# Decoder layer on eight cores: scores of two steps made together, value products in 32-column tiles, filler pieces dealt out anew

### What is the reference?

```python
proj = einsum('bsd,de->bse', x, w_in)
b_c, c_c, h_c, z_c, q, k, v, z_a = split(proj, 8, axis=-1)
...
z = einsum('bhqd,bhkd->bhqk', q / 8, k)
neg_log_keep = where(strict, softplus(z), 0.0)
after = cumsum(neg_log_keep, axis=3, reverse=True) - neg_log_keep
w = where(strict, exp(log_sigmoid(z) - after), 0.0)
o = einsum('bhqk,bhkd->bhqd', w, v)
...
x = layer_norm(2 ** 0.25 * x + einsum('bse,ed->bsd', mix, w_out))
```

### What was edited?

Value products take a quarter of the array's columns each (32) and so twice as many matmuls, the shape of the sums that come right before them. Even steps make no scores; odd step n makes those of n + 1 and n + 2. ScalarE and VectorE take their softplus operations in pairs in odd steps, and HALF_PIECES is new: an even step has 1 piece ahead of its sums and 5 to 12 behind, an odd step mostly 4 ahead and 8 to 20 behind.

```diff
-HALF_PIECES = [3, 12, 2, 7, 5, 12, 1, 11, 3, 11, 4, 6, 9, 8, 12, 10, 4, 11, 4, 6, 7, 4, 4, 16, 7, 10, 3, 16, 7, 6, 6, 9, 0, 9, 2, 10, 2, 5, 7, 10, 2, 8, 2, 6, 1, 11, 0, 1]
+HALF_PIECES = [1, 7, 4, 12, 1, 8, 4, 16, 1, 7, 4, 12, 1, 12, 7, 19, 1, 7, 4, 13, 1, 9, 4, 17, 1, 11, 4, 20, 1, 8, 7, 12, 1, 6, 4, 10, 1, 7, 4, 12, 1, 5, 4, 8, 1, 11, 0, 1]
...
+def scored_in(n):
+    return [m for m in (n + 1, n + 2) if m < NS] if n % 2 == 1 else []
...
     # values(n), TensorE
-                        for parity in range(2):
-                            cols = slice(pair * PART + parity * HEAD_DIM, pair * PART + (parity + 1) * HEAD_DIM)
-                            last = mm(seen(o_acc[head_rows(parity), :], n)[:, at, :], a[:, b // SUB, b % SUB, cols],
+                        for quarter in range(PART // QUAD):
+                            parity, dims = quarter // 2, slice(quarter * QUAD, (quarter + 1) * QUAD)
+                            cols = slice(pair * PART + dims.start, pair * PART + dims.stop)
+                            last = mm(seen(o_acc[dims, :], n)[:, at, :], a[:, b // SUB, b % SUB, cols],
                                       seen_by(c[:, n % 2, :], n, parity)[:, at, :],
...
     # step n, TensorE
                 if n >= 1:
                     values(n - 1)
-                if n + 2 < NS:
-                    scores(n + 2)
+                for m in scored_in(n):
+                    scores(m)
                 for u, piece in FILLS[2 * n + 1]:
                     unit_piece(u, piece)
...
     # step n, ScalarE
                 background(point(n, 1))
-                if n + 1 < NS:
+                if n % 2 == 0:
                     softplus_high(n + 1)
+                for m in scored_in(n):
+                    softplus_exp(m)
                 background(point(n, 2))
-                if n + 2 < NS:
-                    softplus_exp(n + 2)
+                for m in scored_in(n):
+                    softplus_ln(m)
                 background(point(n, 3))
-                if n + 2 < NS:
-                    softplus_ln(n + 2)
+                if n % 2 == 1 and n + 1 < NS:
+                    softplus_high(n + 1)
...
     # step n, VectorE
                 background(point(n, 0))
-                if n + 1 < NS:
+                if n % 2 == 0:
                     add_carry(n + 1)
                 background(point(n, 1))
-                if n + 2 < NS:
-                    hide_future(n + 2)
-                    clamp(n + 2)
+                for m in scored_in(n):
+                    hide_future(m)
+                    clamp(m)
+                if n % 2 == 0:
+                    softplus_low(n + 1)
                 background(point(n, 2))
-                if n + 1 < NS:
+                for m in scored_in(n):
+                    softplus_guard(m)
+                    if m == n + 1:
+                        add_carry(m)
+                background(point(n, 3))
+                if n % 2 == 1 and n + 1 < NS:
                     softplus_low(n + 1)
-                background(point(n, 3))
-                if n + 2 < NS:
-                    softplus_guard(n + 2)
```

More of the change, by code:

```diff
@@ L188 @@
     if _unit[0] == "k":
-        assert HALF_OF_END[_u] <= 2 * (step_of(_unit[1] // HP, SUB * _unit[2] + SUB - 1) - 2), _unit
+        assert HALF_OF_END[_u] <= 2 * (step_of(_unit[1] // HP, SUB * _unit[2] + SUB - 1) - 1), _unit
     if _unit[0] == "v":
@@ L299 @@
     12: [('x', 4, None)],
-    14: [('w', 0, 2, None)],
+    15: [('w', 0, 2, None)],
     17: [('w', 3, 2, None)],
```

### What does the profiler show before the change?

How to read it: one execution, slowest core, us unless ns; L and a number is a source line. 1 busy time by engine, 2 the same in 40 slices (tenths; PEclk the granted TensorE clock), 3 DMA queues, 4 the chain that set the end, 5 groups by cost and what they waited for, 6 DMA issues and landing times.

```text
span 324.7 us, 6749 instructions; the slowest of 8 cores (321.7 to 324.7 us)
## 1 busy us (share of the span) xinstructions
PE 313.3 (96%) x2878; PEld 213.4 (66%) x2878; DVE 213.8 (66%) x341; ACT 186.4 (57%) x259; POOL 49.3 (15%) x47
## 2 busy tenths in 40 slices
PE   8699999999999999999999999999999999999991
PEld 3588446844688856788884677575876577774440
DVE  2647757557774466556567788497779987867076
ACT  3637544355655347536646777976577667656221
POOL 2000000010011102202021101222321312322203
PEclk9799999999999999999999999999999999999997
DMA  6999930067243202224332325031224141000003
GB/s 143 265 331 317 342 112 0 12 253 222 73 124 103 67 0 67 67 65 131 84 113 68 111 92 154 34 131 51 80 67 130 68 129 68 2 0 2 0 2 130
DMA packets 12415, 34.17 MB, mean 105 GB/s; under 512 B 1632, under 2 KB 3680, under 8 KB 12384
## 3 DMA queue, kind: packets, MB, share of 16 engines
q1 hardware_dynamic: 11808, 33.21, 32.3%
q10 hardware_dynamic: 576, 0.52, 0.7%
HBM read 32.68 MB, written 1.05 MB: 104 GB/s over the span
## 4 chain that ended last, share of the span: by engine, by line
PE 92%; DVE 3%; DMA 2%; ACTq 0%; issue 0%; ACT 0%; DVEq 0%
PE proj L748 71%; PE arg L796 5%; PE o_acc L825 5%; PE arg L774 4%; PE arg L748 3%; DMA k_all<-in_w_blocks_dram 2%; PE sums L786 2%; PE arg L868 2%; DVE stats L1255 1%; DVE raw L1251 1%; DVE raw L1265 1%; PE proj L868 0%; ACTq L640 0%; DVE raw L1293 0%; DVE v_all L1073 0%
## 5 line engine op out<-in xcount | busy, mean ns | idle before, releaser
L1315 POOL TENSOR_TENSOR wt_lo<-wt,wt_hi 128x640 f16<-128x640 f32 (+11 forms) x24 | 39.4, 1640 | 234.1 <-ACT wt_hi L970 234.1
L748 PE MATMUL proj<-w_hi,xt_hi 128*128 128x256 f16 x224 | 62.0, 277 | 2.7 <-DVE w_lo L1063 2.6
L748 PE MATMUL proj<-w_hi,xt_lo 128*128 128x256 f16 x224 | 62.0, 277 | 0.0
L748 PE MATMUL proj<-w_lo,xt_hi 128*128 128x256 f16 x224 | 62.0, 277 | 0.0
L748 PE MATMUL proj<-xo_hi,w_hi 128*128 128x256 f16 (+1 forms) x192 | 53.3, 277 | 0.0
L748 PE MATMUL proj<-xo_lo,w_hi 128*128 128x256 f16 (+1 forms) x192 | 53.2, 277 | 0.0
L748 PE MATMUL proj<-xo_hi,w_lo 128*128 128x256 f16 (+1 forms) x192 | 53.2, 277 | 0.0
L748 PE MATMUL proj<-xt_hi,w_hi 128*128 128x512 f16 x128 | 48.6, 380 | 0.0
L748 PE MATMUL proj<-xt_lo,w_hi 128*128 128x512 f16 x128 | 48.5, 379 | 0.0
L748 PE MATMUL proj<-xt_hi,w_lo 128*128 128x512 f16 x128 | 48.5, 379 | 0.0
L1131 DVE SCALAR_TENSOR_TENSOR sp<-sums,sp 1x160 f32<-1x160 f32 (+10 forms) x84 | 27.6, 329 | 25.0 <-PE sums L786 24.0
(11 more groups left out here) (125 smaller groups left out, 515.3 us busy)
## 6 DMA issues: line engine op xcount, KB each, us to landing
raw<-in_w_blocks_dram SPq DMA_DIRECT2D x20, 512.0 KB, 3.7
raw<-in_x_blocks_dram SPq DMA_DIRECT2D x8, 512.0 KB, 4.5
raw<-in_w_out_dram SPq DMA_DIRECT2D x8, 512.0 KB, 3.6
k_all<-in_w_blocks_dram SPq DMA_DIRECT2D x5, 512.0 KB, 10.2
v_all<-in_w_blocks_dram SPq DMA_DIRECT2D x3, 512.0 KB, 12.1
v_all<-in_x_blocks_dram SPq DMA_DIRECT2D x3, 512.0 KB, 11.5
raw<-in_x_own_dram SPq DMA_DIRECT2D x4, 288.0 KB, 12.5
raw<-in_x_own_rows_dram SPq DMA_DIRECT2D x2, 512.0 KB, 4.0
```

The costliest lines, as they stand in the source:

```text
L748: last = mm(bank_of(u)[:, cols], lhs, rhs, start=start, stop=stop, skip_group_check=True)
L1315: nc.gpsimd.tensor_tensor(seen(wt_lo[:, n % 2, :], n), seen(wt[:, :], n), seen(wt_hi[:, n % 2, :], n), ALU.subtract).then_inc(wtl_done, 1)
```

### How fast was the old version?

| what | value |
|---|---|
| the three timed runs | 326.1, 351.06, 351.47 us |
| median | 351.06 us |
| the profiled execution, span of the slowest core | 324.7 us (a run of its own, beside the timed ones) |
| TensorE matmuls busy | 313.3 us, 96% of the span |
| VectorE busy | 213.8 us, 66% |
| ScalarE busy | 186.4 us, 57% |
| GpSimd busy | 49.3 us, 15% |
| chain that ended last | TensorE 92% of the span, VectorE 3%, DMA 2% |
| matmuls in all | 2878 |

### What happened to the run time?

The edit cost 13.9% of the run time.

The kernel after is slower: 372.42 and 373.51 us against 326.1 us, a ratio of 1.139 with a 95% interval of 1.135 to 1.143 (the medians of all five runs each are 394.78 and 351.06 us).

A forecast was written before the change was run, and what follows sets the result against it. TensorE, busy 96% of the span, was taken to bound the kernel. Waits of 14 us less 3.3 us saved (4.3 less perhaps 1) made about 10 us net, added to the median: 358 us, between 331 and 366.

The forecast's parts named there:

- Direction: Whole kernel: slower by over 2% had chance 0.60, within 2% 0.26, faster by over 2% 0.14.
- TensorE bounds the kernel, only its own work and new waits count: Attention steps: TensorE is busy 96% of the span and waits for almost nothing, so only its work and new waits count.
- A change of the array's shape costs 0.12 us: Between sums, values and scores on TensorE: each change of tile shape costs about 0.13 us, counted as 0.12.
- The forecast of 4.3 us for 36 such changes: Attention steps: an even step has two shape changes, an odd step three, instead of four; 36 fewer save 4.3 us.
- Twice the value matmuls give back 1 us in narrow steps: Value products: twice the matmuls at half the columns lose perhaps 1 us of the saving in narrow steps.
- The wait of TensorE for the softplus chains of the even steps, 14 us in all: Even steps' scores come one step later, the softplus chain must fit behind them; TensorE waits 14 us together.
- the sum: Step 20: softplus operations with handovers about 9.3 us, against twelve filler pieces 4.7 and second scores 0.7; TensorE waits about 4.
- 16 or more cost nothing: Even steps with 16 or more filler pieces behind the scores lose nothing to the softplus chain.

### Why the prediction missed the size of the loss

The main cause: the change makes the scores of every even step one step later, right ahead of the filler (pieces of the projections) behind which the whole softplus chain of that step has to fit, on ScalarE and VectorE, which also do background work in between. It doesn't fit. TensorE's matmuls, which before never waited for the last operation of that chain (sp_lo, the low part of the softplus values), wait 27.4 us for it after, in eight places of up to 5.3 us. With the value products put back and the rest of the change kept, the kernel took 373.5 and 375.5 us, as long as with all of it (372.4 and 373.5 us); with the value products alone changed it took 324.4 us against 326.1 us. The increase of the profiled span, 371.7 - 324.7 = 47.0 us, is 36.7 us in which TensorE isn't busy and 10.3 us in which it is. The idle part is the 27.4 us, 6.6 us more of waits for projection units that ScalarE and VectorE now take late (7.0 us against 0.4 us), 1.2 us at one matmul for which the trace names no cause, and 1.5 us at the loads of the start, which differ from core to core (2.2 us on core 0). The busy part is the clock, which is halved behind the long waits.

Point by point:

- Direction: slower was forecast with a chance of 0.60, by the right mechanism. The forecast was a net loss of 10 us (358 us on the median, up to 366); the measured loss is 46 to 47 us, over four times as much.
- "TensorE bounds the kernel, only its own work and new waits count": held. Its busy time was 96% of the span before, and its new waits and its slower work make up nearly the whole loss.
- A change of the array's shape costs 0.12 us: held. With sums and values in one shape, the values of step 20 started 0.19 instead of 0.30 us behind the sums. The Trainium skill says in "TensorEngine Tiling (Array Packing)", Key Properties, that a change of tiling mode drains the engine; the trace agrees, with 0.11 us for it. The forecast of 4.3 us for 36 such changes wasn't measured as a whole. The 24 of the value products would be 2.6 us at 0.11 us each; with them alone the kernel took 324.4 instead of 326.1 us, and over the cores of one session the median span fell by 1.4 us.
- Twice the value matmuls give back 1 us in narrow steps: in line with what was measured, but not separated. With 16 columns each they took 0.51 us against 0.48 us for half as many, in step 20 with 192 columns 0.61 against 0.62 us. The 1.4 us gained instead of 2.6 leave room for 1 us, and are as small as the spread between cores and runs.
- The wait of TensorE for the softplus chains of the even steps, 14 us in all: this step failed; 27.4 us were measured. For step 20 the sum said 4 us and 4.27 was measured, for step 22 4.5 and 5.30; but steps 6, 12, 16 and 18 were given 1 to 2 us each, without a working, and had 4.28, 4.05, 4.38 and 3.94. (Step 12 has 17 pieces behind the scores; by the forecast's own words, that 16 or more cost nothing, it should have had no wait.) What the sum left out is the background work between the chain's operations. In step 6 ScalarE stood 1.38 us for an unfinished unit between exp and ln and took 0.60 us to copy it, and VectorE split a weight for 1.22 us between the carry and sp_lo. With the chain moved ahead of that background work, the waits fell to 13.1 us in all: steps 6, 12, 16 and 18 had 1.18, 0, 1.78 and 0 us (ahead of steps 12 and 18 TensorE stood 3.25 and 2.28 us for late units instead), steps 20 and 22 still 3.90 and 4.70. So the 14 us come close in sum to what is left with the background work out of the way, though not step by step.
- The close hit in step 20 is partly luck. The chain was put at 9.3 us and took 9.5, but the sum has the hides and clamps of both steps in series ahead of exp (2.6 us), where exp needs only the first pair, done after 1.3 us. It left out the exp of the other step ahead of ln (about 0.8 us) and the copy of a unit that made exp 0.8 us late. The errors nearly cancel.
- Units taken late: put at nothing in the forecast. TensorE waits for accumulators and values of finished units that ScalarE and VectorE take late: 7.0 us after against 0.4 us before, and 12.0 us in the kernel that puts the chain ahead of the background work.
- The clock: put at nothing in the forecast, which took the filler's time from stretches at full clock. Behind each of the six long waits TensorE worked at a granted clock of 0.50 to 0.60 for some 4 us. With 23 us of useless matmuls put into those waits, the kernel took 362.3 to 363.3 us instead of 372.4 to 373.5 us: about 10 of the 47 us, of which the clock has about 9. The Trainium skill describes this in "TensorE: Matmul & The Clock Gate", HAM oscillation: a wait between bursts of matmuls puts the array back to half rate, and the next burst starts cold. The trace agrees behind the six waits of 3.9 to 5.3 us; behind a wait of 2 us it came on four of the eight cores only.

The new deal of pieces is not to blame. With the old deal and the scores still in pairs, cores had spans of 373.7 to 377.1 us beside 368.8 to 371.8 us with the new one, about 5 us more. The deal was a help, but with 40.1 us of waits without it and 27.4 with it, not enough of one.

What stays open: how the waits for late units divide between ScalarE's and VectorE's share, what the 1.2 us without a named cause are, and how much the halved number of shape changes around the scores was worth by itself; no kernel had the pairing without the waits.

### What carries over to other kernels?

Before two steps are merged to save drains of TensorE, count how long the dependent chain of the other engines has to hide and what else these engines do in between, in program order: copies and splits of background work lengthen the chain, and so does a wait for a unit that the filler has yet to finish. The drains here were worth 0.11 us each, one missed chain 4 us. A wait of about 4 us on a busy TensorE is to be priced at about 6 us, since most of the next 4 us then runs at half clock (an estimate: 11.3 us lost behind six waits); if such a wait can't be avoided, matmuls in it pay, here even by zeros.

### What did the runs show of the hardware?

- Six waits of 3.9 to 5.3 us were each followed by some 4 us at a granted clock of 0.50 to 0.60, on all eight cores of the kernel after much alike (0.50 to 0.62). Filled with matmuls by zeros but for 0.4 to 0.6 us, they weren't: on the slowest core the clock was 1.00 for the 4 us behind each of the six.
- A wait of 2 us brought it at some times and not at others. Behind the same 1.98 us wait for k_all of the kernel after, in one execution, the clock of the next 4 us was 1.00 on cores 0, 1, 4 and 5 and 0.59 to 0.66 on cores 2, 3, 6 and 7. Behind waits of 0.9 to 1.5 us it was 1.00 on every core. Core 0 and core 3:

```profile
90.54:94.50 3.96, 3.96 (x86) 3.41 (x87) 2.20 (x7) 1.61 (x3) 0.92 (x1) 1.00 0.33 109
...
89.94:93.94 4.00, 4.00 (x75) 2.95 (x76) 2.16 (x7) 1.60 (x3) 0.92 (x1) 0.59 0.23 90
```

- Matmuls of 16 columns in 32-column tiles follow each other closely: 48 of them, with their weight loads, filled the 0.51 us from 79.02 to 79.53 us after the change, 10.6 ns each; 24 in 64-column tiles took 0.48 us (81.54 to 82.02 us before), 20 ns each. Both stretches hold the change of shape behind them.

```profile
79.02 0.27 PE L831 MATMUL o_acc<-wt_hi,v_all 128*32 128x16 f16 x16
...
79.53 0.27 PE L779 MATMUL arg<-q_hi,k_all 64*128 64x48 f16 x8
...
81.54 0.29 PE L825 MATMUL o_acc<-wt_hi,v_all 128*64 128x16 f16 x8
...
82.02 0.29 PE L774 MATMUL arg<-q_hi,k_all 64*128 64x64 f16 x8
```
